# Opening of a two-block transformer kernel: where eight modulation tiles land, and which engine sums them

## The edit

Seven of the eight tiles get places of their own in `pool`, with a semaphore each, and are asked for ahead of the stream; the eighth (tile 5) takes slot 0 of the ring, and the first projections' weights the slots behind it. Unit 2 moves from VectorE to TensorE: its 64 one-column matmuls stand behind the eight of unit 1. Behind them TensorE gets 26 filler matmuls of 128 columns whose result nobody reads. VectorE's split of the first weights (`lower(*both("cq", l))`) moves from ahead of `shift_gain` to behind the third chunk of h, and ScalarE waits for unit 2 ahead of its part of that split instead of behind it.

```diff
@@ -420,11 +420,15 @@
         return w.rearrange("(k p) n -> p k n", p=P)[:, :, a:b]
 
 
-    ADA_FIRST, ADA_MATMUL = (0, 3, 1, 2), 3
+    ADA_FIRST, ADA_MATMUL = (0, 3, 1, 2), (3, 2)
+    EARLY_AT = (0, 2048, 10240, 14848, 6144, 8192, 16896)
+    early = dict(zip([2 * i + a for i in ADA_FIRST for a in range(2)],
+                     [split(pool[:, a:a + SLOT], KD, 256) for a in EARLY_AT]))
+    early_loaded = [sem(f"early_loaded{i}") for i in range(len(early))]
     ADA_LATER = {("ukv", 0): (0, 4), ("zb1", 0): (0, 5), ("qc1", 0): (1, 0)}
     ADA_SPREAD = {("gcols", 0, 0): (1, 2), ("gcols", 0, 3): (1, 3), ("gcols", 0, 5): (1, 1),
                   ("gcols", 1, 0): (1, 4), ("gcols", 1, 3): (1, 5)}
-    ADA_UNITS = [(0, 0), (0, 1), (0, 2)] + [u for _, u in ADA_LATER.items()]
+    ADA_UNITS = [(0, 0), (0, 1)] + [u for _, u in ADA_LATER.items()]
     ADA_SLOW = [u for _, u in ADA_SPREAD.items()]
 
     def ada_tiles(lu, i):
@@ -439,7 +443,8 @@
         if l == 0:
             for i in ADA_FIRST:
                 for j in (2 * i, 2 * i + 1):
-                    item(("ada", l, j), cols("w_ada", l, 256 * j, 256 * j + 256))
+                    if j not in early:
+                        item(("ada", l, j), cols("w_ada", l, 256 * j, 256 * j + 256))
         edges = [("cq", 0, 256), ("ckv", 256, 416), ("za", 416, 672), ("za1", 672, 928), ("qb", 928, 1440),
                  ("kvb", 1440, 1696), ("zb", 1696, 2208), ("qc", 2208, 2464),
                  ("qc1", 2464, 2720), ("kc", 2720, 2976), ("kc1", 2976, 3232), ("vc", 3232, 3488),
@@ -841,16 +846,25 @@
         mean_square(("pre", 0), KD, 1024)
 
         pe.wait_ge(vecs_ready, when(vecs_ready, "c_act"))
-        b = claim("gemm", ("mod", 0, ADA_MATMUL), modsum_ready, 0, ADA_MATMUL)
-        for a in range(2):
-            w = take("ada", 0, 2 * ADA_MATMUL + a)
-            for j in range(2):
-                for k in range(KD):
-                    m = nc.tensor.matmul(b[:, 2 * a + j:2 * a + j + 1], w[:, k, P * j:P * j + P],
-                                         c_act[:, k:k + 1], start=(k == 0), stop=(k == KD - 1))
-        m.then_inc(psum_ready, wrote("mod", 0, ADA_MATMUL))
-        for a in range(2):
-            release("ada", 0, 2 * ADA_MATMUL + a)
+
+        def modulation_products(i):
+
+            b = claim("gemm", ("mod", 0, i), modsum_ready, 0, i)
+            for a in range(2):
+                at = 2 * i + a
+                if at in early:
+                    pe.wait_ge(early_loaded[list(early).index(at)], 16)
+                w = early[at] if at in early else take("ada", 0, at)
+                for j in range(2):
+                    for k in range(KD):
+                        m = nc.tensor.matmul(b[:, 2 * a + j:2 * a + j + 1], w[:, k, P * j:P * j + P],
+                                             c_act[:, k:k + 1], start=(k == 0), stop=(k == KD - 1))
+            m.then_inc(psum_ready, wrote("mod", 0, i))
+            for a in range(2):
+                if 2 * i + a not in early:
+                    release("ada", 0, 2 * i + a)
+
+        modulation_products(3)
         def scores(u):
             br, l, i, _ = u
             b = claim("attn", ("s", br, l, i), *((exp_ready, "exp", br, l, i) if br == "a" else (scored, br, l, i)))
@@ -957,8 +971,11 @@
 
         for l in range(L):
             if l == 0:
-                for i in range(3):
+                for i in range(2):
                     modulation(0, i)
+                modulation_products(2)
+                for _ in range(26):
+                    nc.tensor.matmul(bank[order["attn"][3]][:, 0:P], mean[1024], ident, start=True, stop=True)
             else:
                 token_squares(("pre", l))
                 keep_busy(4)
@@ -1751,12 +1768,12 @@
                     fetch(loaded_tables, dst, C[name])
                 ticks.counts[("loaded_tables", "all")] = ticks.counts["loaded_tables"]
 
-                modulation(0, ADA_MATMUL)
+                modulation(0, 3)
                 for i in range(2):
                     modulation(0, i)
+                modulation(0, 2)
                 for n in range(2):
                     form_upper(n)
-                modulation(0, 2)
                 for c in range(0, KD, 2):
                     act.wait_ge(h_ready, when(h_ready, "pre", l, c + 1))
                     nc.scalar.activation(h_hi(c, 2), h[:, c:c + 2], ACT.Copy)\
@@ -2241,22 +2258,28 @@
             V.memset(mean[n], 1.0 / n).then_inc(consts_set, tick(consts_set, "mean"))
         def modulation_step(l, i, k):
 
-            first_tile, second_tile = (where["ada", l, 2 * i + a] for a in range(2))
+            ready = (l, i) in ((0, 0), (0, 1))
+            tiles = () if ready else [where["ada", l, 2 * i + a] for a in range(2)]
             if k == 0:
                 group = ADA_SLOW if (l, i) in ADA_SLOW else ADA_UNITS
                 n = group.index((l, i)) - (1 if group is ADA_SLOW else 2)
                 if n >= 0:
                     dve.wait_ge(psum_ready, when(psum_ready, "mod", *group[n]))
-                for s in (first_tile, second_tile):
+                for a in range(2 * ready):
+                    dve.wait_ge(early_loaded[list(early).index(2 * i + a)], 16)
+                for s in tiles:
                     dve.wait_ge(slot_loaded[s % RING], loaded_at[s])
             else:
                 dve.wait_ge(ada_step, ticks.counts["ada_step"])
-            sums, at = ada_sum(l, i), first_tile % RING
-            beside = at + 1 < RING
+            sums = ada_sum(l, i)
+            at = list(early).index(2 * i) if ready else tiles[0] % RING
+            at = EARLY_AT[at] if ready else at * SLOT
+            beside = EARLY_AT.index(at) + 1 < len(EARLY_AT) and at + SLOT in EARLY_AT if ready else at // SLOT + 1 < RING
             if beside:
-                pair = ring[:, at * SLOT:(at + 2) * SLOT].rearrange("p (a s) -> p a s", a=2)
+                pair = (pool if ready else ring)[:, at:at + 2 * SLOT].rearrange("p (a s) -> p a s", a=2)
             for a in ((slice(0, 2),) if beside else (0, 1)):
-                w = pair[:, :, 256 * k:256 * k + 256] if beside else stream[(first_tile, second_tile)[a]][0][:, k]
+                w = pair[:, :, 256 * k:256 * k + 256] if beside else \
+                    (early[2 * i + a] if ready else stream[tiles[a]][0])[:, k]
                 if k == 0:
                     m = V.tensor_scalar(sums[:, a], w, c_act[:, k:k + 1], None, ALU.mult)
                 else:
@@ -2475,14 +2498,14 @@
                     m = V.tensor_tensor(h[:, k], x[:, k], r, ALU.mult)
                 m.then_inc(dve_step, tick(dve_step, "xr"))
                 modulation(l, 1)
-                modulation(l, 2)
-                lower(*both("cq", l))
                 dve.wait_ge(dve_step, when(dve_step, "xr"))
                 shift_gain(l)
                 for k in range(KD + 2):
                     if k < KD:
                         V.tensor_scalar(h[:, k], h[:, k], gain[:, k:k + 1], mod[:, k:k + 1], ALU.mult, ALU.add)\
                             .then_inc(h_ready, tick(h_ready, "pre", l, k))
+                    if k == 2:
+                        lower(*both("cq", l))
                     if k >= 3 and k % 2:
                         split_h("pre", l, k - 3)
                 lower(*both("ckv", l))
@@ -3240,6 +3263,8 @@
             sp.dma_start(dst, src).then_inc(expert_loaded[q % ERING], 16)
 
 
+        for n, (j, tile) in enumerate(early.items()):
+            sp.dma_start(tile, cols("w_ada", 0, 256 * j, 256 * j + 256)).then_inc(early_loaded[n], 16)
         for n, (_, copies) in enumerate(stream):
             if n >= RING:
```

## The program it belongs to

```python
c_act = jax.nn.silu(c)                                   # 1 x 1024
for l in range(DEPTH):
    mod = c_act @ w_ada[l] + b_ada[l]                    # 1024 x 3072 weights
    shift, scale, gate = split_cols(mod, (D, D, D))
    h = rms_norm(x, g_pre[l]) * (1.0 + scale) + shift
    (cq, ckv, kr, za, ...) = split_cols(h @ w_in[l], IN_SPLITS)
    ...                                                  # three attention branches, gates
    x = x + gate * rms_norm(y, g_post[l])
```

## The kernel as it stood

| | |
|---|---|
| time, median of 3 runs | 2086.03 us (2085.35 to 2087.61) |
| profiled execution, its own time | 2087.63 us |
| span of the profile | 2085.6 us |
| TensorE (PE) busy | 2027.9 us, 97% |
| VectorE (DVE) busy | 1598.1 us, 77% |
| ScalarE (ACT) busy | 1285.7 us, 62% |
| chain that ended last, by engine | PE 80%, DVE 13%, DMA 3%, ACT 2%, issue 2% |
| PE busy in the first 2.5% of the span | 6 tenths, granted clock 7 tenths |
| DMA engines busy in the first 2.5% | 9 tenths, 294 GB/s |
| the eight first modulation tiles | asked for from 1.65 us, the last of the eight issues ends at 22.86 us |
| wait of VectorE for the eighth tile | 0.94 us, ended at 33.15 us |
| first weights of the projection | asked for from 30.35 us, split by ScalarE from 37.37 us |

### Profiler output for the unedited kernel

How to read it: one execution, slowest core, us unless ns; L and a number is a source line. 1 busy time by engine, 2 the same in 40 slices (tenths; PEclk the granted TensorE clock), 3 DMA queues, 4 the chain that set the end, 5 groups by cost and what they waited for, 6 DMA issues and landing times.

```text
span 2085.6 us, 32334 instructions
## 1 busy us (share of the span) xinstructions
PE 2027.9 (97%) x12532; PEld 1760.7 (84%) x12532; DVE 1598.1 (77%) x1966; ACT 1285.7 (62%) x1611; POOL 96.8 (5%) x58
## 2 busy tenths in 40 slices
PE   6999999999999999999999999999999999999998
PEld 5899999999999989999999787555556888888886
DVE  6667986567885765555644898999998888898896
ACT  2645554555553664333742768989887777677775
POOL 0000000000000300000000000000000000000010
PEclk7999999999999999999999999999999999999999
DMA  9975466565444524555527899999999999999992
GB/s 294 245 235 178 137 181 149 116 189 166 143 141 143 178 82 142 182 182 166 162 84 295 324 379 368 409 396 409 396 409 396 410 405 401 403 390 381 367 385 99
DMA packets 315524, 548.27 MB, mean 263 GB/s; under 512 B 68364, under 2 KB 208576, under 8 KB 315400
## 3 DMA queue, kind: packets, MB, share of 16 engines
q1 hardware_dynamic: 306384, 530.81, 71.9%
q0 software_dynamic: 3168, 11.54, 1.9%
q10 hardware_dynamic: 5848, 4.19, 0.7%
HBM read 539.14 MB, written 7.36 MB: 262 GB/s over the span
## 4 chain that ended last, share of the span: by engine, by line
PE 80%; DVE 13%; DMA 3%; ACT 2%; issue 2%; ACTq 0%; SPq 0%; DVEq 0%
PE bank L748 22%; PE bank L750 22%; PE bank L749 22%; DVE expert_lo L2909 8%; PE bank L695 2%; PE bank L901 1%; PE bank L1331 1%; PE bank L708 1%; DMA pool<-in_od_exp_w 1%; PE bank L733 1%; PE bank L1457 1%; DMA ring<-in_w_in 1%; PE bank L884 1%; PE bank L874 1%; DVE piece_lo L2646 1%
## 5 line engine op out<-in xcount | busy, mean ns | idle before, releaser
L2909 DVE TENSOR_TENSOR expert_lo<-pool,w_hi 128x2048 fp32r<-128x2048 f32 x336 | 751.4, 2286 | 65.9 <-ACT w_hi L2106 65.9
L2106 ACT ACTIVATE w_hi<-pool 128x2048 fp32r<-128x2048 f32 x336 | 622.8, 1912 | 11.7 <-DMA pool<-in_od_exp_w 10.8
L748 PE MATMUL bank<-h_upper,upper 128*128 128x256 f32 x1056 | 312.0, 295 | 3.8 <-DVE h_lo L2446 3.2
L749 PE MATMUL bank<-h_lo,upper 128*128 128x256 f32 x1056 | 299.7, 284 | 0.0
L750 PE MATMUL bank<-h_upper,ring_lo 128*128 128x256 f32 x1056 | 299.6, 284 | 0.0
L2347 DVE TENSOR_TENSOR ring_lo<-ring,upper 128x1024 fp32r<-128x1024 f32 x148 | 180.0, 1222 | 103.2 <-ACT upper L1624 102.7
L748 PE MATMUL bank<-w_hi,xe_hi 128*128 128x512 f32 x560 | 221.0, 395 | 0.0
L2646 DVE TENSOR_TENSOR piece_lo<-ring,piece_hi 128x1024 fp32r<-128x1024 f32 x118 | 145.1, 1237 | 97.3 <-ACT piece_hi L1613 97.0
L750 PE MATMUL bank<-w_hi,xe_lo 128*128 128x512 f32 x560 | 218.3, 390 | 0.0
L749 PE MATMUL bank<-expert_lo,xe_hi 128*128 128x512 f32 x560 | 218.0, 389 | 0.0
L748 PEld LDWEIGHTS bank<-h_upper,upper 128*128 128x128 f32 x1056 | 203.1, 192 | 6.7 <-issue 4.9
(11 more groups left out here) (454 smaller groups left out, 3684.4 us busy)
## 6 DMA issues: line engine op xcount, KB each, us to landing
pool<-in_od_exp_w SPq DMA_DIRECT2D x336, 1024.0 KB, 13.7
ring<-in_w_in SPq DMA_DIRECT2D x48, 1024.0 KB, 5.4
ring<-in_ev_ffn_w SPq DMA_DIRECT2D x33, 1024.0 KB, 5.4
ring<-in_w_ada SPq DMA_DIRECT2D x24, 1024.0 KB, 6.7
ring<-in_od_w_in SPq DMA_DIRECT2D x12, 1024.0 KB, 5.8
ring<-in_ev_w_in SPq DMA_DIRECT2D x10, 1024.0 KB, 5.3
ring<-in_w_in SPq DMA_DIRECT2D x32, 256.0 KB, 4.5
ring<-in_w_out SPq DMA_DIRECT2D x8, 1024.0 KB, 5.0
```

The costliest lines, as they stand in the source:

```text
L748: nc.tensor.matmul(b, left[0], right[0], start=first, stop=False, skip_group_check=True)
L749: nc.tensor.matmul(b, left[0], right[1], start=False, stop=False, skip_group_check=True)
L2106: nc.scalar.activation(w_hi[q % HIS], ring_slot(q), ACT.Copy)\
L2909: V.tensor_tensor(low_slot(q), ring_slot(q), w_hi[q % HIS].bitcast(F32), ALU.subtract)\
```

## Measured

Change in run time: +0.53%.

| | before | changed |
|---|---|---|
| median time | 2086.76 us (2085.26 to 2088.81, 6 runs) | 2097.43 us (2095.09 to 2102.75, 6 runs) |
| ratio to before | | 1.0053, 95% interval 1.0041 to 1.0066 |
| span of the profiled execution | 2085.6 us | 2093.2 us |
| one-column products of unit 2 | none on TensorE | 34.22 to 48.01 us |
| first matmul of the projection | 44.36 us | 56.44 us |

The kernel became slower by 0.53%, about 11 us. A second timing of the same changed kernel gave 1.0050 (1.0035 to 1.0065). The profiled execution of the changed kernel is one of its two quickest (2095.28 us, the lowest is 2095.09), and that of the kernel before is above its median, so the spans show 7.6 us of the loss; the opening shows 9.8.

What follows compares the result with a forecast made beforehand. The prediction took the opening to be bound by a chain on VectorE, with DMA saturated but setting little. Projection at 52.1 us against a start worth 46.6 made 5.5 us of loss; forecast 2091.0 us, range 2083.5 to 2093.5.

Steps and rivals of the forecast that it cites:

- the clock stays low under the new products: Unit 2 on TensorE: its one-column matmuls don't hold the clock up and start low, at 0.50.
- case for the other side: Clock up under unit 2, which ends at 40.6 us; projection at 45.4, time 2083.5 us; faster by over 0.2%: chance 0.06.
- the price of unit 2: Unit 2 on TensorE: 64 matmuls at 0.19 us make 12.2 us, from 34.2 to 46.4 us.
- 26 fillers take 5.5 to 5.9 us: Between unit 2 and the projection on TensorE: priced from ten in 2.28 us at low clock; projection begins at about 52.1.
- the forecast loss of 5.5 us: Start of the projection: 52.1 us, near the upper clock, against 46.6 us as the worth of the start before.
- the fillers cover the wait for the first pieces: Behind unit 2: first products ready some 4.8 us later, within the 5.5 to 5.9 us of the fillers.
- the moved split costs: Split of the weights behind unit 2: 2.0 us ScalarE and 2.35 VectorE of some 4.8 us to the first products.
- the loss is kept: Behind the opening: the 5.5 us lost stay lost, since TensorE is busy nearly throughout.
- the early loads bring little: Earlier requests for weights give little back, since waits for them stood off the chain; no size given.

## Afterwards

### Why the prediction was right in its direction and wrong in its size

**The main cause.** The change made the kernel 11 us slower (ratio 1.0053, interval 1.0041 to 1.0066) because 6 us of VectorE work were replaced by 13.8 us of TensorE work on the same chain. Unit 2 of the modulation (512 of the columns that the first projection needs) is summed on TensorE by fp32 products that move one column each, and under such products the granted clock fell to 0.50 (1.2 GHz) and stayed there, though TensorE was busy without a gap. With 128 equal columns moved in place of one, by both units that TensorE sums, and ScalarE reading one column of each 128, unit 2 took 10.0 us, the clock came up to 1.00 while it ran, the fillers behind it took 6.0 us instead of 8.8, and the kernel took 1.0005 of the time before (0.9995 to 1.0016). With unit 2 back on VectorE and the early loads kept it took 1.0001 (0.9991 to 1.0010).

**Where the opening's time went**, by the moment at which ScalarE reads the projection's first result, taken from one trace each: 52.34 us before (first line below); the early loads are in all that follow: 58.62 with unit 2 on TensorE alone (6.3 later); 60.53 with the split of the weights also moved behind it (1.9 more); 62.11 with the 26 fillers (1.6 more). Together 9.8 us. Openings of one kernel differ by up to 2 us between executions, but that comes ahead of unit 2; counted from the end of unit 2 the last three are 10.2, 12.5 and 14.1 us (13.8 in a second trace of the changed kernel).

```profile
52.34 0.38 ACT L1769 ACTIVATE sq<-bank 128x256 f32<-128x256 f32 x1 [3.72 <-PE bank L750]
...
62.11 0.38 ACT L1786 ACTIVATE sq<-bank 128x256 f32<-128x256 f32 x1 [4.59 <-PE bank L755]
```

**Right: the clock stays low under the new products.** The prediction had read from the trace of before that one-column matmuls ran into the low clock without TensorE ever idling, and put all of unit 2 there. That is what happened, from 34.2 to 48.0 us. The Trainium skill, TensorE: Matmul & The Clock Gate, section Why this matters for your kernels, advises to keep TensorE continuously busy to get past the low clock. By that advice unit 2 would have come to the upper clock and the time to about 2083.5 us, the prediction's case for the other side; the trace does not agree: 13.8 us of unbroken one-column work stayed at 0.50.

**Size off by 1.6 us: the price of unit 2.** The prediction put 64 records at 0.19 us, 12.2 us, from 11 records counted in a window of 2 us. The timeline has 64 in 13.65 us, 0.213 each. A count in a window includes instructions that reach over its edges; starts per stretch give the true spacing. The same holds for the 20 in 2 us at the upper clock, from which the case for the other side priced unit 2 at 6.4 us: the starts there lie 0.110 us apart, which makes 7.0.

**The step that failed: "26 fillers take 5.5 to 5.9 us".** The fillers are the matmuls behind unit 2 whose result nobody reads. From the end of unit 2 to the projection they took 8.4 us (48.0 to 56.4), the last part of it already at the upper clock. An fp32 matmul written once in this program stands in the profile as two records: 26 written are 52 recorded. The row used for the price, ten records in 2.28 us, was for five written matmuls (`keep_busy(5)` in the kernel before). The one-column products are doubled in the same way: what the description and the prediction call 64 matmuls of a unit are 32 written and 64 recorded, and the eight with the column of ones are four; their prices were taken by the record, so this did no harm. That put the projection at 56.4 instead of 52.1 us: 1.6 us from unit 2 and 2.7 from the fillers. Both added to the forecast loss of 5.5 us make 9.8, the shift that the traces show. The claim that the fillers cover the wait for the first pieces fell with it: the pieces were ready at 53.0 us. With 13 fillers (26 records) the projection began at 53.2 us, at the upper clock; with none it began at 53.3 us, at the low one, and its first result came 1.6 us earlier than with 26. Of the 6.4 us between the forecast of 2091.0 and the measured 2097.4 these two terms are 4.3. The rest is 0.5 that the forecast took off its own loss of 5.5 without a term for it, 0.7 by which the median of the kernel before rose with three more runs, and 0.9 of loss beyond what the opening shows.

**Right: the moved split costs.** The forecast was 4.8 us from the end of unit 2 to the first products; the pieces were ready 5.0 us after it, and 3.2 us lay between them once the split was put back.

**Right, on the whole: the loss is kept.** The kernel is bound by TensorE almost throughout, and 11 us of loss in the time stand against 9.8 in the opening. The kernel with 13 fillers does not fit this: its first result came 6.5 us late and its time rose by 0.4 to 4.4 us (see Open). Single executions are no proof of it: the two profiled ones lay 7.6 us apart at their ends, and one with unit 2 on VectorE read its first result 3.1 us late and still ended 1.0 us before the kernel before, with some 10 us less at the low clock behind its opening.

**Right in the price, wrong in the reason: the early loads bring little.** The time with the early loads alone was the same (1.0001, 0.9991 to 1.0010). The prediction's reason was that waits for weights stood off the chain. One stood on it: in the kernel before, VectorE waited 0.94 us for the eighth tile, which landed at 33.0 us, and went on with unit 2 from there. What the traces show is that asking earlier hardly brought the data earlier. In the changed kernel the eighth tile was asked for 3.7 us earlier and landed at 33.2 us, and the first weights were asked for 8.4 us earlier (21.98 against 30.35 us) and landed at 37.6 us against 37.3. In the changed kernel the DMA moved 340 to 356 GB/s from 15 to 25 us without a break, and the tiles landed one after the other in the order in which they were asked for. Kernel before (chain, then timeline), then the changed kernel (timeline, then issues from 15 to 25 us, the last figure being us to landing):

```profile
22.27 10.75 DMA ring<-in_w_ada
33.15 0.49 DVE L2261 TENSOR_SCALAR probsT<-ring,small 128x512 f32<-128x512 f32 x1 [0.94 <-DMA ring<-in_w_ada]
...
18.56 3.38 SPq L3273 DMA_DIRECT2D ring<-in_w_ada  x1
...
ring<-in_w_ada SPq DMA_DIRECT2D x1, 1024.0 KB, 14.6
```

**Open.** With 13 fillers instead of 26 the time fell from 1.0053 (1.0050 when timed again) to 1.0012, by about 8 us going by the ratios and by 4.4 to 5.6 us going by the medians, but the opening in the traces is only 3.3 us shorter, and so are the spans. The kernel without fillers and with the split put back had its first result as early as the one with 13 (58.62 and 58.86 us) and took 1.0036 (1.0023 to 1.0048) against 1.0012 (1.0002 to 1.0021). So the opening is not all. What the record shows is that the clock drops to 0.50 again for a few us at several places behind the opening, in every trace and not equally often: behind 70 us for 26 us in all with 13 fillers, for 32 us in the other. Over its ten executions the kernel with 13 fillers had a mean granted clock of 0.987, the changed kernel 0.985 over eleven. That difference is some 8 us more at the low clock, worth up to 4 us (an estimate from the two clocks and the span). What sets these later drops was not tested.

### What to carry to other kernels

Before work moves from a busy VectorE to TensorE, price it at the clock that this kind of work gets there: look for the same shape in the trace already, and see what the granted clock did under it. Fillers count against the chain from their first instruction, so take their number from the gap that they have to fill and from records of the profile, not from calls in the program. And work that needs no result of the long step, here the split of the weights, belongs ahead of the wait for it. Asking earlier for data brings nothing while the DMA is already saturated.

### What the runs showed of the hardware

- Matmuls with one moving column did not hold the granted clock up. In every trace with them it fell from 1.00 to 0.50 between 24 and 28 us, in the middle of 64 of them back to back; with 128 moving columns it stayed at 1.00 through the same weight loads. Wide products were the quicker ones, 7.31 us for 64 records against 8.56 to 11.26 in seven traces.
- From start to start, records of one-column fp32 products lay 0.213 us apart at clock 0.50 and 0.110 us at 1.00; those of 128 columns 0.219 us at 0.50 (the first 26 fillers) and 0.112 us at 1.00. Moving 128 columns instead of one hardly changed the price; the low clock doubled it.
- An fp32 matmul written once left two records: 26 fillers written, 52 recorded; 32 products of a unit written, 64 recorded.
- Of the eight tiles of 1 MB the first six landed 3.0 to 3.2 us apart, and the last one came at 33.2 us when asked for at 18.6 us, at 33.0 us when asked for at 22.3.
- The moment at which the clock falls differs between executions of one kernel: unit 3 took 8.93 us in one execution of the changed kernel, where the clock fell at 26.4 us, and 11.26 in another, where it fell at 24.7.
